# Loading the first half of the output weights earlier in the queue of a hybrid decoder layer

**Trace summary.** How to read it: one execution, slowest core, us unless ns; L and a number is a source line. 1 busy time by engine, 2 the same in 40 slices (tenths; PEclk the granted TensorE clock), 3 DMA queues, 4 the chain that set the end, 5 groups by cost and what they waited for, 6 DMA issues and landing times.

```text
span 362.6 us, 4713 instructions; the slowest of 8 cores (358.5 to 362.6 us)
## 1 busy us (share of the span) xinstructions
PE 271.2 (75%) x1623; PEld 143.1 (39%) x1623; DVE 233.2 (64%) x556; ACT 150.5 (42%) x384; POOL 105.3 (29%) x110
## 2 busy tenths in 40 slices
PE   5899999999999999796475747296671756634683
PEld 2666555677678857783121111021140201101251
DVE  2689798489998584976974437934449733443552
ACT  1733324697875702145352323432252522322323
POOL 2000000174960001274435333075330383350000
PEclk9999999999999999897867587699696675555556
DMA  7999999999999999999999999999999999999981
GB/s 172 318 336 337 350 345 338 342 327 327 337 343 342 334 332 343 333 331 331 347 334 344 344 342 340 341 335 315 343 322 347 336 343 343 350 342 333 291 299 43
DMA packets 18459, 117.37 MB, mean 324 GB/s; under 512 B 2178, under 2 KB 2434, under 8 KB 6658
## 3 DMA queue, kind: packets, MB, share of 16 engines
q0 software_dynamic: 9648, 67.11, 54.3%
q1 hardware_dynamic: 8642, 49.88, 41.0%
q10 hardware_dynamic: 146, 0.07, 0.1%
HBM read 116.80 MB, written 0.26 MB: 323 GB/s over the span
## 4 chain that ended last, share of the span: by engine, by line
DMA 46%; PE 28%; DVE 12%; ACT 6%; issue 4%; POOL 3%; POOLq 0%; SPq 0%; DVEq 0%
DMA ring<-in_experts,expert 19%; DMA ring<-in_experts,half_row 9%; DMA ring_more<-in_experts,expert 8%; DMA ada_early<-in_ada 5%; DMA wa_raw<-in_w_a 4%; PE bank L1704 3%; PE bank L1301 3%; PE bank L1302 2%; PE bank L1303 2%; DMA x<-in_x 2%; PE bank L1370 2%; PE bank L1500 2%; POOL ring L555 2%; PE bank L1377 1%; PE bank L1512 1%
## 5 line engine op out<-in xcount | busy, mean ns | idle before, releaser
L1704 PE MATMUL bank<-ring,diag 128*64 128x512 f32 x128 | 47.6, 852 | 38.1 <-ACT diag L836 38.0
L555 POOL DMA_INDIRECT ring<-in_experts,expert x41 | 46.7, 1138 | 71.6 <-PE bank L1704 42.3
L1266 DVE CUSTOM_DVE_ANT_0 dot_junk<-ring,h_tok 128x1024 f32<-128x1024 f32 x32 | 38.7, 1225 | 36.0 <-DMA ring<-in_experts,expert 35.2
L831 ACT ACTIVATE gelu<-dots 128x1 f32<-128x1 f32 x64 | 12.8, 201 | 85.0 <-DVE dots L1266 84.9
L1704 PE MATMUL bank<-ring_more,diag 128*64 128x512 f32 x64 | 22.7, 795 | 17.3 <-ACT diag L836 17.3
L1704 PEld LDWEIGHTS bank<-ring,diag 128*64 128x64 f32 x128 | 10.1, 181 | 63.4 <-issue 63.4
L1266 DVE CUSTOM_DVE_ANT_0 dot_junk<-ring_more,h_tok 128x1024 f32<-128x1024 f32 x16 | 19.4, 1223 | 19.1 <-DMA ring_more<-in_experts,expert 18.9
L501 POOL TENSOR_TENSOR wv_lo<-wv_raw,wv_hi 128x512 fp32r<-128x512 f32 x8 | 10.9, 1369 | 69.1 <-DVE score L964 67.7
L555 POOL DMA_INDIRECT ring_more<-in_experts,expert x20 | 21.7, 1087 | 30.9 <-PE bank L1704 29.1
L1266 DVE CUSTOM_DVE_ANT_0 dot_junk<-ring,h_group 128x1024 f32<-128x1024 f32 x12 | 14.8, 1230 | 20.5 <-DMA ring<-in_experts,expert 14.8
L1709 PE MATMUL bank<-ring,diag 128*32 128x256 f32 x96 | 12.1, 590 | 15.8 <-ACT diag L836 13.6
(11 more groups left out here) (334 smaller groups left out, 568.6 us busy)
## 6 DMA issues: line engine op xcount, KB each, us to landing
ada_raw<-in_ada SPq DMA_DIRECT2D x8, 1024.0 KB, 18.3
wa_raw<-in_w_a SPq DMA_DIRECT2D x8, 872.0 KB, 14.8
ada_early<-in_ada SPq DMA_DIRECT2D x6, 1024.0 KB, 19.1
wqo_raw<-in_w_qo SPq DMA_DIRECT2D x8, 512.0 KB, 9.5
wout<-in_wout SPq DMA_DIRECT2D x4, 1024.0 KB, 15.0
wq<-in_wq SPq DMA_DIRECT2D x4, 1024.0 KB, 18.6
wg<-in_g SPq DMA_DIRECT2D x4, 1024.0 KB
x<-in_x SPq DMA_DIRECT2D x4, 512.0 KB, 8.6
```

The costliest lines, as they stand in the source:

```text
L555: pool.indirect_dma_start(out=ring_slot(n), out_offset=None, in_=experts, in_offset=bass.IndirectOffsetOnAxis(ap=expert[:, pair, k:k + 1], ...
L831: own.do(A(gelu[:, n:n + 1], dots[:, n:n + 1], ACT.Gelu))
L1266: V.tensor_tensor_reduce(out=dot_junk[:, n % 2, :], in0=ring_slot(n)[:, 0:D], in1=tokens, scale=1.0, scalar=0.0, op0=ALU.mult, op1=ALU.add ...
L1704: ins = mm(y_bank[below(half), :], diag[:, n % 2, :], v[:, half * D // 2:(half + 1) * D // 2], start=(n == 0), stop=(n == JOINT - 1))
```

**Old kernel.**

| | before |
|---|---|
| time, median of 3 | 362.71 us (362.38 to 363.25) |
| profiled execution, its own time | 364.65 us |
| its span on the slowest core (7) | 362.6 us |
| spans of the 8 cores | 358.5 to 362.6 us |
| TensorE, VectorE, ScalarE, GpSimd busy | 75%, 64%, 42%, 29% |
| DMA: moved, mean rate | 117.37 MB, 324 GB/s |
| chain that ended last | DMA 46%, PE 28%, DVE 12%, ACT 6%, issue 4%, POOL 3% |
| DMA engines, 40 slices | 7, then 9 in all slices up to the last, 1 |

**Computes.**

```python
ada = silu(c) @ w_ada + b_ada
sh1, sc1, g1, sh2, sc2, g2 = split(ada, 6)
h = rmsnorm(x, norm1_g) * (1 + sc1) + sh1
mq, mk, mv, mo, mi, mf, aq, ak, av, iq, ik, iw = split_cols(h @ w_in + b_in)
mq, mk = silu(causal_conv([mq, mk], conv_qk))
hm = headnorm(mlstm(mq, mk, mv, mi, mf)) * sigmoid(mo)      # 4 heads of 128
ha = headnorm(dsa(aq, ak, av, iq, ik, iw))                  # 8 heads of 64, top-128 keys
x = x + g1 * (concat(hm, ha) @ w_out)
h2 = rmsnorm(x, norm2_g) * (1 + sc2) + sh2
x = x + g2 * peer(h2, w_peer_q, sub_keys, peer_u, peer_v)   # 8 heads, 16 experts each, gathered rows
out = rmsnorm(x, final_g)
```

**Change tried.** The load of the first MB of output weights is issued right behind query/gate load 3; before, it stood behind loads 4 and 5 and the third value load; that of the second MB stands ahead of query/gate load 6, where it stood behind it. The waits of each load stay with it: `wout_load(0)` waits for the last of `h`, `wout_load(1)` for 16 reductions of the modulation, `wqo_load(k)` for the product of load k - 3, `wv_load(2)` for two value splits. Homes, sizes and all other engines' programs are unchanged.

```diff
             wqo_load(3)
+            wout_load(0)
             wqo_load(4)
             wqo_load(5)
             wv_load(2)
-            wout_load(0)
+            wout_load(1)
             wqo_load(6)
-            wout_load(1)
             wqo_load(7)
             wv_load(3)
             block_pair_load(0)
```

**Effect.** The edit cost 1.3% of the run time.

| | before | after |
|---|---|---|
| time, median of 10 | 363.35 us (362.38 to 365.06) | 368.64 us (366.02 to 371.99) |
| ratio, 95% interval | | 1.0126 [1.0079, 1.0173] |
| the same two kernels, measured again | 363.47 us | 367.53 us, ratio 1.0091 [1.0057, 1.0125] |
| profiled execution: its time, slowest span | 364.65, 362.6 us | 366.96, 364.8 us |
| mean span of the 8 cores | 360.4 us | 362.3 us |

The change makes the kernel slower by about 1%.

What follows compares the result with a forecast made beforehand. It took TensorE, then the wait chain through VectorE and ScalarE, as the bound to the first gather, with DMA busy too. Waits of 1.3 and 0.9 us delay the gather 2.2; about half stays: 362.7 + 1.1 = 363.8 us, range 362.4 to 365.3.

Steps and rivals of the forecast that it cites:

- the last term of the sum: At the end of the kernel: about half of the gathers' 2.2 us delay stays, 1 us, entered as 1.1 us.
- No idle transfer time to win before 150 us: DMA engines, 60 to 150 us: share 0.95 or more throughout; filling the gap at 75 to 80 us wins 0.25 us at most.
- TensorE waits 1.3 us for query/gate load 4: TensorE at 85.19 us: the first MB queued ahead pushes the load's landing from 83.4 to 86.5 us, 1.3 us of waiting.
- ScalarE gets the third value load 3.1 us late and hands the delay on to the gate row: Value load lands at 89.5 us; ScalarE slips up to 3.1 us; gate row at about 101; TensorE waits another 0.9 us.
- The first gather 2.2 us later: First gather, at 149 us before: TensorE's waits for load 4 and the gate row sum to about 2.2 us of delay.
- The second MB harmless: Query/gate loads 6 and 7, landing 4.1 and 1.5 us early before the change, should still be in time.
- Half of the delay absorbed, 1.1 us in the end: Transfers from 152 us on: gathers 2 us later widen the hole, but only about half, 1 us, stays to the end.
- the share of 0.81 at 152 us: DMA share at 152 to 153 us before the change, where weight loads run out and only one gather is queued.
- the backlog that was to hide it: Rival: backlog at 150 us hides the 2.2 us, early weights fill gaps before 90 us; 362.4 us, no separate chance given.
- The gathers behind it keep the engines full to the end: DMA engines after the hole: later gathers keep them full, given as the reason about half the delay, 1 us, stays.

**Why the prediction was wrong.**

I forecast 363.8 us, 1.1 us slower, and the kernel took 368.64 us (by the second measurement, ratio 1.0091, 3.3 us more than before). The direction and the path were right; the last term of the sum, what reaches the end, was three times too small.

**The main cause.** The first MB of output weights, issued ahead of a query/gate load and of the third value load, delays both by one MB of a full transfer queue; TensorE and ScalarE need them at once, so the first expert gather (the first load whose addresses are computed) starts 2.3 us later (mean of the cores, 148.54 to 150.85 us); and because the fixed loads run out at that very time, the DMA engines stand idle meanwhile (mean share 0.72 instead of 0.96 from 150 to 160 us) and nothing later refills the hole. Moved alone, the first MB made the kernel 1.0061 [1.0036, 1.0087] times as long; the second MB alone 0.9992 [0.9969, 1.0015]. Holding back only the gathers, with the old order of loads, made it 1.0063 times as long and, held back twice as long, 1.0224.

**No idle transfer time to win before 150 us: right.** From 60 to 100 us, on the core profiled, the DMA share went from 0.99 to 1.00 and the rate from 334 to 333 GB/s.

**TensorE waits 1.3 us for query/gate load 4: right.** 1.29 us on the core profiled, 0.94 to 1.60 on all.

**ScalarE gets the third value load 3.1 us late and hands the delay on to the gate row (a row that ScalarE copies and TensorE then transposes), for which TensorE waits 0.9 us: right, a little small.** ScalarE started on the load 3.76 us later (3.9 in the mean), the gate row came at 101.50 instead of 97.99 us, TensorE waited 0.73 us. The row had lain ready for 0.94 us before (97.99 + 0.36 to 99.29 us); 3.51 less 0.94 is 2.57 us, which is the delay of the first gather. With the MB ahead of the value load only, so that load 4 was in time, the loss was still 1.0082 [1.0038, 1.0126] and the gate row's wait 2.1 us in the mean: the value load is enough by itself, and the wait for load 4 only takes its share of the same slip.

**The first gather 2.2 us later: right.** 2.63 us on the core profiled, 2.31 in the mean.

**The second MB harmless: right**, 0.9992.

**Half of the delay absorbed, 1.1 us in the end: this step failed.** Hardly anything was absorbed. The mean DMA share of the cores from 150 to 160 us fell from 0.96 to 0.72, 2.4 us of idle time for a delay of 2.3 us. By bytes it is the same: from 150 to 170 us a core moved 276 instead of 320 GB/s in the mean, 0.88 MB less, which takes 2.6 us at the 341 GB/s of the stretch behind. The mean span of the eight cores grew by 1.9 us between the two profiled executions, and by 2.8 us over the executions of the second measurement. The time is that of the slowest core, and it grew by more, 3.3 us: in the second measurement the slowest core ended 1.8 us behind the mean of the eight before, and 3.0 us behind it with the change. My sum had no term for this wider spread, and what makes it is shown for single cores only (last section).

I had seen the share of 0.81 at 152 us, and took it for the edge of a reserve, when it was its end. An estimate from the traces of before and after says so. At 329 GB/s in the mean 49.3 MB were moved by 150 us, of 49.88 MB of fixed loads (those that depend on no computed address); the other 0.6 MB last to 151.8 us, and the first gather (1 MB, 3.1 us) behind them to 154.9. The second gather was issued at 152.0 us. In the kernel after, a gather issued at 151.79 us, with nothing ahead of it, moved from about 154.3 us on (DMA share 0.29 from 152 to 154 us, 0.78 from 154 to 155), 2.5 us behind its issue. With the same 2.5 us the second gather of before could move from 154.5 us. That leaves 0.4 us of slack, for a delay of 2.3; the backlog that was to hide it was not there. "The gathers behind it keep the engines full to the end" was nearly true (a share of 0.98 to 0.99 on the core profiled from 170 to 350 us, 0.54 from 350 to 355), but it is a reason why a hole stays, not why it shrinks: an engine that is always full cannot catch up.

How much is absorbed depends on when the fixed loads end. On a slower chip, where the kernel before takes 369.65 us, the rate up to 150 us was 323 GB/s (with the second MB alone moved), by the same estimate the loads last to 154.4 us, and the second gather is issued at 153.3 us, which leaves 1.8 us. There a train of gathers 3.7 us late, with the old order of loads, lengthened the mean span of the cores by 2.3 us, and the first MB moved alone, with the first gather 2.6 us late, by 1.7. On the faster chip a train 8.4 us late lengthened it by 7.9 us. The chips differ in more than this, and no run gave both the same delay, so the dependence is argued from these numbers and not shown by itself.

**What to carry to other kernels.**

In a kernel whose transfers never rest, ask of every stretch which side is about to run dry: find the time at which the loads that depend on nothing end (bytes over rate) and the time at which the first load that depends on computed addresses starts. If the second is not well ahead of the first, each us by which the compute path slips is a us of idle transfers, and it stays to the end. Moving a load up in a full queue moves those that it overtakes back by at least its size over the rate (here 3.1 us by estimate, 3.6 and 3.8 us measured); put it behind whatever an engine is waiting for by then, however idle the queue's program looks.

**What was not expected of the hardware.**

A wait of TensorE can cost more than itself. With the MB ahead of the value load only, after TensorE had stood 2.71 us the granted clock was 0.50 from 104 to 107 us, and a 128x512 matmul took 0.63 us instead of 0.39, until 107.4 us; five of the eight cores lost clock there. The length of the wait did not decide it alone: a core that waited 1.74 us lost clock, one that waited 1.78 us did not. With the first MB alone, one core waited 2.28 us for load 4, ran the matmuls after it at 0.63 us each up to 93.5 us (granted clock 0.50 from 91 to 93 us), and had its first gather at 155.90 us, 3.5 us behind the mean of all; it was the slowest core of the run (370.1 us). In the second measurement of the changed kernel one core was granted 0.93 from 80 to 90 and 0.90 from 90 to 100 us, behind waits of 0.71 and 1.15 us, and it, too, was the slowest (366.8 us; the next 363.7). The Trainium skill, "TensorE: Matmul & The Clock Gate", section "Part 1: The HAM clock gate", says that the clock is passed at full or half rate by how busy the array has been of late; the two levels and their order here agree. Since the time is that of the slowest core, a wait that drops the clock on some cores only can widen the spread, and the spread did grow (the slowest core from 1.8 to 3.0 us behind the mean in the second measurement); how much of that, and of the 1%, comes from the clock was not measured by itself.

On the core profiled the rate of the transfers just after the hole was lower at the same share (282 GB/s at 0.99 from 160 to 170 us, where 331 was before). In the ten us ahead of that it was higher for its share (251 at 0.68, where 327 at 0.98 was before), so over the 20 us most of this cancels. Why the bytes are spread so stays open.
